# Moving two SBUF tiles, and the place of the modulation fold in two feed-forwards

## The edit

The tiles `grow` (4,096 bytes in each partition) and `stat` (128 bytes) are allocated behind `nb` and no longer in front of `hboth`. So `hboth`, `oh`, `ol`, `pTh`, `pTl` and the constants up to `nb` start 4,224 bytes lower, behind tiles of whole kilobytes; the tiles behind `nb` stay where they were. In the first two feed-forwards the fold goes from ahead of the last down products to the place between the banks of the first and the second 128 tokens, and VectorE's `modulation` and `gains` go from ahead of the next chunk's subtraction to the place between the second and third residual update. The third feed-forward keeps its order.

```diff
         adacc = sb("adacc", [D])
         xr = sb("xr", [TT, D])
-        grow = sb("grow", [D])
-        stat = sb("stat", [32])
...
         nb = sb("nb", [KT, S])
+        grow = sb("grow", [D])
+        stat = sb("stat", [32])
         SCR = 14400
...
                 for i in range(FSTEP - 1):
                     step(f, b, i)
-                if f == 0:
-                    modulation(1, psX[:, 0, :], 0, 16)
-                    gains(0)
-                if f == 1:
-                    modulation(3, psX[:, 0, :], 24, 64)
-                    gains(1)
-                    gains(2)
                 if f == 2:
                     modulation(4, psX[:, 0, :], 64, 72)
                     half_gate(64)
                 else:
                     lo(b + 33)
                 for n in range(4):
+                    if n == 2 and f == 0:
+                        modulation(1, psX[:, 0, :], 0, 16)
+                        gains(0)
+                    if n == 2 and f == 1:
+                        modulation(3, psX[:, 0, :], 24, 64)
+                        gains(1)
+                        gains(2)
                     ready = (sem("rows_done"), 3 * f + n + 1) if n < 3 else (sem("wt_used"), b + 33)
...
                 for g in range(2):
                     down_high(b + 32, g, 2, False)
                     down_low(b + 32, g, 2, True).then_inc(sem("rows_done"), 1)
+                if f < 2:
+                    ada_fold((2, 8)[f], psX[:, 0, :], (0, 24)[f], (16, 64)[f])
                 down_high(b + 31, 3, 0, False)
                 down_low(b + 31, 3, 0, False).then_inc(sem("wt_used"), 1)
...
                 pe.wait_ge(sem("gate_sum"), sums(f + 1))
-                ada_fold((2, 8, 9)[f], psX[:, 0, :], (0, 24, 64)[f], (16, 64, 72)[f])
+                if f == 2:
+                    ada_fold(9, psX[:, 0, :], 64, 72)
                 last_downs(b, f)
```

More of the change, by code:

```diff
@@ L2160, in down, with ada_fold @@
                 ins.then_inc(sem("wt_used"), 1)
+            def ada_fold(blocks, bank, c0, c1):
+                pe.wait_ge(sem("ada_part"), blocks)
+                for q in range(4):
+                    ins = pe.matmul(bank[32 * q:32 * q + 32, 256 + c0:256 + c1], cst("fold"), ada_parts[:, 4 * c0 + q:4 * c1:4],
+                                    start=True, stop=True, skip_group_check=True)
+                ins.then_inc(sem("ada_fold"), 1)
             def last_downs(b, f):
@@ L2178, in last_downs @@
                     down_low(b + 32, g, 2, True).then_inc(sem("rows_done" if g == 2 else "wt_used"), 1)
[L2180 to L2186, removed]
             def ffn(b, f, m):
```

## The program it belongs to

```python
def conv_glu(h, w_gate, w_up, conv_w, conv_b, w_down):      # first feed-forward
    a = h @ w_gate
    u = h @ w_up
    ...
    return (jax.nn.gelu(c, approximate=False) * u) @ w_down

def swiglu(h, w1, w3, w2):                                  # second and third
    return (jax.nn.silu(h @ w1) * (h @ w3)) @ w2

def modulate(x, g, shift, scale):
    return rms_norm(x, g) * (1 + scale[:, None, :]) + shift[:, None, :]

def second_block(x, c, ..., ada_w, ada_b, norm_g, ...):
    cond = jax.nn.silu(c)
    for l in range(DEPTH):
        mod = (cond @ ada_w[l] + ada_b[l]).reshape(B, N_SUBLAYERS, 3, D_MODEL)
        h = modulate(x, norm_g[l, 0], mod[:, 0, 0], mod[:, 0, 1])
        x = x + 0.5 * mod[:, 0, 2][:, None, :] * swiglu(h, ffn1_w1[l], ffn1_w3[l], ffn1_w2[l])
        h = modulate(x, norm_g[l, 1], mod[:, 1, 0], mod[:, 1, 1])
        y = hybrid_mixer(h, ...)
        x = x + mod[:, 1, 2][:, None, :] * y
        ...
```

## Where the time went without the edit

| | |
|---|---|
| median of three runs | 1025.33 us |
| the profiled execution | 1018.49 us, span 1016.7 us |
| TensorE matmul busy | 956.1 us, 94% |
| TensorE weight load busy | 827.8 us, 81% |
| VectorE busy | 796.4 us, 78% |
| ScalarE busy | 534.9 us, 53% |
| granted TensorE clock, 200 to 340 us (first feed-forward) | 1.00 |
| granted TensorE clock, 590 to 625 us (behind the second) | 0.90 |
| the last load of `grow` | issued at 1004.24 us, 4.54 us long, last in the chain of waits but for the output's VectorE work |

### One profiled run, no edit

The page is one execution under the profiler, slowest core; times in us unless marked ns, Lnnn a source line. Parts: engine busy times, 40 slices in busy tenths (PEclk is TensorE's granted clock), DMA queues, the critical chain, the costliest instruction groups (busy, mean ns, idle before and its releaser), DMA issues.

```text
span 1016.7 us, 14296 instructions
## 1 busy us (share of the span) xinstructions
PE 956.1 (94%) x5619; PEld 827.8 (81%) x5619; DVE 796.4 (78%) x1062; ACT 534.9 (53%) x686; POOL 9.6 (1%) x13
## 2 busy tenths in 40 slices
PE   6999979999999998999999989999999999999994
PEld 6989847888888876878888868988889788888883
DVE  5897985798889876878998978879975777755552
ACT  4987265644444466644444446556466464444440
POOL 1000000000000000000000000000000000000000
PEclk9999989999999999899999999999999999999997
DMA  8754222686877756298989746554333748655521
GB/s 263 237 171 131 95 83 83 215 289 220 282 234 255 245 211 219 90 285 321 328 319 363 284 113 185 166 166 124 99 110 125 233 150 294 227 189 189 190 99 63
DMA packets 141305, 201.94 MB, mean 199 GB/s; under 512 B 13392, under 2 KB 111690, under 8 KB 141258
## 3 DMA queue, kind: packets, MB, share of 16 engines
q1 hardware_dynamic: 140730, 199.72, 59.3%
q0 software_dynamic: 528, 1.59, 0.5%
HBM read 200.23 MB, written 1.06 MB: 198 GB/s over the span
## 4 chain that ended last, share of the span: by engine, by line
issue 41%; PE 37%; DVE 13%; DMA 4%; ACT 4%; SPq 0%; POOL 0%; DVEq 0%; ACTq 0%; POOLq 0%
PE psX L1860 13%; PE psX L1825 7%; PE psA L2140 4%; PE psA L2141 4%; PE psA L2147 4%; DVE wlo L1023 3%; DMA raw<-in_w_in 2%; DMA scr<-in_ada_w 2%; ACT whi L500 1%; PE psX L1837 1%; PE psX L1839 1%; PE psX L1838 1%; DVE scr L1207 1%; DVE scr L1197 1%; DVE adacc L1424 1%
## 5 line engine op out<-in xcount | busy, mean ns | idle before, releaser
L1023 DVE TENSOR_TENSOR wlo<-raw,whi 128x2048 fp32r<-128x2048 f32 x151 | 345.2, 2288 | 79.3 <-ACT whi L500 78.9
L500 ACT CAST whi<-raw 128x2048 fp32r<-128x2048 f32 x150 | 286.0, 1911 | 113.2 <-PE psA L2147 81.7
L1860 PE MATMUL psX<-hboth,whi 128*128 128x512 f32 x960 | 233.3, 395 | 0.0
L1860 PEld LDWEIGHTS psX<-hboth,whi 128*128 128x128 f32 x960 | 178.3, 188 | 39.9
L1825 PEld LDWEIGHTS psX<-hboth,wlo 128*128 128x128 f32 x1184 | 149.9, 188 | 5.4
L1825 PE MATMUL psX<-hboth,wlo 128*128 128x256 f32 x1184 | 152.6, 281 | 0.0
L757 ACT COPY scr<-psX 128x512 f32<-128x512 f32 x60 | 35.2, 587 | 138.8 <-PE psX L1825 138.8
L2140 PE MATMUL psA<-whi,oh 128*128 128x512 f32 x264 | 105.9, 401 | 2.1 <-DVE ol L1449 2.1
L2141 PE MATMUL psA<-whi,ol 128*128 128x512 f32 x264 | 105.6, 400 | 0.0
L2147 PE MATMUL psA<-wlo,oh 128*128 128x512 f32 x264 | 70.0, 396 | 0.0
L2140 PEld LDWEIGHTS psA<-whi,oh 128*128 128x128 f32 x264 | 50.7, 192 | 13.0 <-ACT whi L500 2.3
(11 more groups left out here) (379 smaller groups left out, 1470.2 us busy)
## 6 DMA issues: line engine op xcount, KB each, us to landing
raw<-in_ffn_w SPq DMA_DIRECT2D x66, 1024.0 KB, 5.3
scr<-in_ada_w SPq DMA_DIRECT2D x36, 1024.0 KB, 7.5
raw<-in_w_in SPq DMA_DIRECT2D x33, 1024.0 KB, 5.5
raw<-in_w_ffn_gate SPq DMA_DIRECT2D x11, 1024.0 KB, 5.3
raw<-in_w_ffn_up SPq DMA_DIRECT2D x11, 1024.0 KB, 5.3
raw<-in_w_ffn_down SPq DMA_DIRECT2D x11, 1024.0 KB, 4.9
raw<-in_w_out SPq DMA_DIRECT2D x8, 1024.0 KB, 5.0
raw<-in_w_ple_gate SPq DMA_DIRECT2D x4, 1024.0 KB, 5.0
```

The costliest lines, as they stand in the source:

```text
L500: a_.copy(whi[b % 3][:, :], raw[b % 3][:, :]).then_inc(sem("hi_ready"), 1)
L1023: v_.tensor_tensor(wlo[b % 3][:, :], raw[b % 3][:, :], whi[b % 3][:, :].bitcast(F32), ALU.subtract).then_inc(sem("lo_ready"), 1)
L1860: pe.matmul(psX[:, 2 * n + t, :], kview(whi[b % 3], KT)[:, k, P * t:P * t + P], hboth[:, k, :, :].rearrange("p x s -> p (x s)"), start=(k ...
```

## On the chip

The edit saved 0.97% of the run time.

The kernel after takes 1015.09 us (median of four runs, 1012.79 to 1017.1), the kernel before beside it 1025.1 us (1024.25 to 1025.58): a ratio of 0.9903, interval 0.9879 to 0.9926.

What follows compares the result with a forecast made beforehand. The prediction took TensorE's wait between two feed-forward stages as the limit where the change acts. Only the second feed-forward gains, the first and the address nothing: 1025.33 - 1.3 = 1024.0 us, range 1021.0 to 1026.2.

Steps and rivals of the forecast that it cites:

- The step that failed: Gate and down products: the moved tiles start 4,224 bytes lower; both take 232.5 ns, so the address gets no time.
- the fold: End of second feed-forward: 18 down products run inside TensorE's wait, first result used 1.35 us earlier, some 1.3 us surviving.
- The rival: End of the chain: gate row's last load takes 7.8 us instead of 4.5, giving 1027.3 us; chance of slower 0.11.

## Review

### Why the prediction was wrong

**The main cause is the start of the operand tiles.** Counted from the first tile, `hboth`, `oh` and `ol` started 128 bytes past a whole kilobyte before the change and start on one after it (a whole kilobyte is called the border here). With the tiles moved and the fold left alone, the kernel took 1018.95 us against 1024.29 us; the medians are 5.3 us apart, and the ratio over all runs, 0.9932, is 7.0 us. With the fold moved and the tiles left alone it took 1023.54 us, a ratio of 0.9989: 1.1 us. The two ratios together make 0.9921, inside the interval of the whole change (0.9879 to 0.9926). From the other side, with the fold moved in both, the kernel with the tiles in their old place took 8.5 us more (1023.54 against 1015.09 us). The runs with the tiles alone spread with the mean granted clock, from 1011.76 us at 0.978 to 1019.77 us at 0.970. At 0.975 one of them took 1015.7 us, where two runs of the whole change took 1015.88 and 1014.3 us; before the change nine runs at 0.976 took 1022.64 to 1025.65 us.

**The step that failed** was the one that gave the address no time. The prediction saw that the gate product streams a moved tile and the down product streams an unmoved one, and that both took 232.5 ns for 512 columns, and took this as its reason. But a product has two operands from SBUF. The gate product streamed `hboth`, 128 bytes off, and loaded an aligned weight chunk; the down product streamed an aligned chunk and loaded `oh` or `ol`, 128 bytes off. Equal times for two products that each have one operand off the border show nothing about the border. The prediction named this in half a sentence ("though each product has a moved tile on one of its sides") and still took the size as zero, with no row in which both operands were on the border. With 128 bytes put back in front of `hboth`, `oh` and `ol`, the gate products went back from 3.64 to 3.73 us for sixteen and the down products from 1.81 to 1.86 us for eight; with `oh` and `ol` alone off the border, the down products took 1.86 us and the gate products 3.66 and 3.65 us.

**How 5 ns become 7 us.** Between the starts of neighbouring large products (128 rows and columns of weights, 200 to 245 ns apart for 512 streamed columns and 90 to 130 ns for 256, so that waits and half-clock stretches are left out) the traces show, for 512 columns, a mean of 232.6 ns before and 227.7 ns after, and for 256 columns 118.8 and 119.7 ns. Some 2,100 of the first kind and 2,800 of the second make an estimate of 2,100 x 4.9 ns - 2,800 x 0.9 ns = 7.8 us less. In the chain of waits it is 0.25 us in each step of a feed-forward, 16.82 to 16.57 us. TensorE was busy for all of the 140 us looked at in the first feed-forward, so there the saving goes straight on to the next stage.

**What was right: the fold.** The prediction forecast 1.3 us for letting 18 down products run inside TensorE's wait for the modulation's last piece, because VectorE's next subtraction, not TensorE, would then set the first residual update. That is what the trace shows, at the end of the second feed-forward. Counted from the start of the last up products there (the 16 that use the low half of the weights), the first residual update started at 12.33 us instead of 13.77 us, 1.44 us earlier (forecast 1.35), and the next stage 1.22 us earlier; with the fold moved alone it was 1.11 us. The modulation, which the prediction put at 0.6 us between the second and third update, stayed hidden: the third update still waited 1.34 us for its products. At the end of the first feed-forward no gain was forecast; there the next stage came after 13.45 us before, and after 13.44 us with the fold moved alone.

At the end of the second feed-forward, in all six kernels with the fold moved and whatever the place of the tiles, the first update came after 12.26 to 12.34 us and the next stage after 22.24 to 23.16 us. Without the move these took 13.77 and 23.97 us before, and 15.11 and 25.78 us with the tiles moved alone. So in these profiles the fold won more beside the moved tiles, 25.78 - 22.75 = 3.0 us. But the kernel with the tiles alone ran at the lower clock for longer behind its 4.40 us wait (some 5.3 us, before 2.7 us), and that was seen once. How much the fold adds beside the moved tiles in the timed runs stays open.

**What did not happen: a slower last load.** The rival put the last load of the gate row at up to 7.8 us in its new place. It took 4.78 us, 0.24 us more than before; with the fold moved alone and the tile in its old place it took 4.70 us.

**Legal is not the same as fast.** The Trainium skill, in the page "SBUF — State Buffer", section "Operand start alignment", asks that an operand start at a multiple of its element size and adds "This is about legality, not speed". Both layouts keep that rule, and their speeds differ here: 232.6 against 227.7 ns. The Trainium skill, in the same page, section "Specifications (TRN2)", gives lines of 16 bytes and a price for crossing into a new one; 128 bytes are whole lines, so by that alone the shift would cost nothing, and the measurement says otherwise.

**What stays open.** Why 128 bytes cost time and 256 do not was not tried. In the products followed here the weight chunk (`whi` or `wlo`) always kept its place, so the runs do not separate the start of an operand from its distance to the other operand, and none had both operands off the border.

### What to carry to other kernels

Look at the start of every tile that TensorE reads, streamed or loaded as weights: here a tile of 128 bytes between large ones slowed some two thousand products by 2%, and moving it cost nothing. In this case 256 bytes past the kilobyte were as good as 0, 128 were not. Before equal times of two products are taken to clear a property, check that one of the two is free of it on both operands.

### What the runs showed of the hardware

- A float32r product with an operand that starts 128 bytes past a kilobyte took 232.6 ns from start to start for 512 columns, nine in ten of them between 228 and 241 ns. With both operands on the border the mean is 227.7 ns, and most are 226 or 227 ns. Offsets of 256 and 512 bytes ran as on the border (227.7 ns with either).
- With 256 streamed columns it is the other way round: 118.8 ns off the border, scattered from 115 to 122 ns, 119.7 ns on it, most exactly 120 ns. Why the sign differs was not tried; nor were offsets below 128 bytes.
- In three kernels a wait of TensorE at the end of the second feed-forward was followed by products at half pace: 4.34 us before, 2.98 us after, 4.40 us with the tiles moved alone. With the tiles alone moved, behind the wait of 4.40 us, the timeline shows starts 0.42 us apart and more than 5 us later 0.23 us apart, and the granted clock of 603 to 621 us was 0.83:

```profile
599.70 0.36 PE L2184 MATMUL psX<-scr,con 128*32 128x40 f32 x8 [4.40 <-DVE scr L1430]
...
600.59 0.63 PE L2141 MATMUL psA<-whi,ol 128*128 128x512 f32 x1
601.01 0.63 PE L2140 MATMUL psA<-whi,oh 128*128 128x512 f32 x1
...
605.64 0.39 PE L2141 MATMUL psA<-whi,ol 128*128 128x512 f32 x1
605.87 0.39 PE L2140 MATMUL psA<-whi,oh 128*128 128x512 f32 x1
```

- The wait does not bring this each time. With the tiles 256 bytes past the border the same wait, also 2.98 us long, ended at 597.06 us, and the products behind it ran at the full clock for the next 12 us:

```profile
597.00:609.00 12.00, 8.90 (x48) 6.72 (x49) 9.55 (x16) 8.33 (x17) 0.90 (x1) 1.00 0.55 75
```
